# One of four weight-block sums of each tile pair moved from VectorE to GpSimd

**Trace summary.** The page is one execution under the profiler, slowest core; times in us unless marked ns, Lnnn a source line. Parts: engine busy times, 40 slices in busy tenths (PEclk is TensorE's granted clock), DMA queues, the critical chain, the costliest instruction groups (busy, mean ns, idle before and its releaser), DMA issues. The chain is left out here.

```text
span 3579.7 us, 78806 instructions
## 1 busy us (share of the span) xinstructions
PE 3373.9 (94%) x31594; PEld 3184.0 (89%) x31594; DVE 2386.7 (67%) x4004; ACT 1496.6 (42%) x2772; POOL 520.9 (15%) x672
## 2 busy tenths in 40 slices
PE   6999999888899989999999999988898998999999
PEld 6999998768878889999999999987697887999998
DVE  6949687644655567949687787865454554688593
ACT  5535443342333344525454454433313333455353
POOL 2101203300122202101110011061002221021010
PEclk9999999999999999999999999999999999999999
DMA  2323333383111152323223233335721112523232
GB/s 83 96 87 92 102 99 117 119 276 120 55 40 39 34 186 80 94 84 95 86 86 91 88 95 110 89 112 166 271 83 41 39 48 67 160 80 93 85 91 84
DMA packets 530514, 354.81 MB, mean 99 GB/s; under 512 B 38242, under 2 KB 479501, under 8 KB 529395
## 3 DMA queue, kind: packets, MB, share of 16 engines
q1 hardware_dynamic: 502688, 328.72, 30.0%
q10 hardware_dynamic: 27474, 21.22, 2.0%
HBM read 321.34 MB, written 28.51 MB: 98 GB/s over the span
## 5 line engine op out<-in xcount | busy, mean ns | idle before, releaser
L246 DVE TENSOR_TENSOR slot_lo<-block,slot_hi 128x512 fp32r<-128x512 f32 (+1 forms) x540 | 371.2, 688 | 272.1 <-ACT slot_hi L235 271.0
L235 ACT ACTIVATE slot_hi<-block 128x512 fp32r<-128x512 f32 (+1 forms) x540 | 333.7, 618 | 420.8 <-PE dense L595 257.5
L593 PE MATMUL dense<-ffn_a_hi,slot_hi 128*128 128x288 f32 x1408 | 416.8, 296 | 0.0
L594 PE MATMUL dense<-ffn_a_lo,slot_hi 128*128 128x288 f32 x1408 | 415.4, 295 | 0.0
L595 PE MATMUL dense<-ffn_a_hi,slot_lo 128*128 128x288 f32 x1408 | 414.0, 294 | 0.0
L235 ACT ACTIVATE slot_hi<-sum 128x512 fp32r<-128x512 f32 x318 | 201.1, 632 | 284.0 <-PE dense L377 154.0
L595 PEld LDWEIGHTS dense<-ffn_a_hi,slot_lo 128*128 128x128 f32 x1408 | 265.2, 188 | 0.0
L375 PE MATMUL extra<-h_hi,slot_hi 128*128 128x288 f32 x848 | 252.4, 298 | 12.7 <-DVE proj L481 2.9
L594 PEld LDWEIGHTS dense<-ffn_a_lo,slot_hi 128*128 128x128 f32 x1408 | 264.3, 188 | 0.0
L593 PEld LDWEIGHTS dense<-ffn_a_hi,slot_hi 128*128 128x128 f32 x1408 | 263.8, 187 | 0.0
L1265 PE MATMUL dense<-h_hi,whi 128*128 128x288 f32 x768 | 258.3, 336 | 3.4 <-DVE attn_vtok L1641 3.4
(11 more groups left out here) (458 smaller groups left out, 9497.1 us busy)
## 6 DMA issues: line engine op xcount, KB each, us to landing
block<-in_ffn_w_gate_dram SPq DMA_DIRECT2D x176, 256.0 KB, 3.3
raw<-in_w_in_dram SPq DMA_DIRECT2D x76, 512.0 KB, 3.9
page<-in_cache_v_dram SPq DMA_DIRECT2D x128, 256.0 KB, 5.5
block<-in_ffn_w_down_dram SPq DMA_DIRECT2D x96, 256.0 KB, 2.8
page<-in_cache_k_dram SPq DMA_DIRECT2D x96, 256.0 KB
block<-in_ffn_w_up_dram SPq DMA_DIRECT2D x88, 256.0 KB, 3.0
block<-in_w_in_dram SPq DMA_DIRECT2D x72, 256.0 KB, 3.2
merge_gate<-gates_scratch ACTq DMA_DIRECT2D x16, 864.0 KB, 5.4
```

The source lines that it names most:

```text
L235: self.A.did(act.activation(out, tile, ACT.Copy), f"hi{key}")
L246: self.V.did(dve.tensor_tensor(lo, tile, hi.bitcast(F32), ALU.subtract), f"lo{key}")
L593: pe.matmul(o, w_hi[:, c - lo, :], self.a_hi[:, c, t], start=(c == 0), stop=False)
L594: pe.matmul(o, w_hi[:, c - lo, :], self.a_lo[:, c, t], start=False, stop=False)
```

**Starting point.**

- time, median of 3 runs: 3582.28 us (3575.75 to 3582.38)
- the profiled execution, its own time: 3581.48 us, span 3579.7 us
- TensorE busy: 3373.9 us (94%)
- VectorE busy: 2386.7 us (67%)
- ScalarE busy: 1496.6 us (42%)
- GpSimd busy: 520.9 us (15%)
- granted TensorE clock, mean: 0.981 of full speed

**Reference program.**

```python
def swiglu(h, w_gate, w_up, w_down):
    return (jax.nn.silu(h @ w_gate) * (h @ w_up)) @ w_down

for l in range(DEPTH):
    x = x + 0.5 * swiglu(rms_norm(x, W['ffn1_norm'][l]), W['ffn1_w_gate'][l], W['ffn1_w_up'][l], W['ffn1_w_down'][l])
    h = rms_norm(x, W['mix_norm'][l])
    proj = h @ W['w_in'][l]
    ...
    x = x + 0.5 * swiglu(rms_norm(x, W['ffn2_norm'][l]), W['ffn2_w_gate'][l], W['ffn2_w_up'][l], W['ffn2_w_down'][l])
```

**Change tried.** GpSimd computes T3 of each tile pair in place of VectorE, into the same tile and from the same blocks. VectorE's T1, which overwrites one of T3's inputs, now waits for GpSimd's T3, and ScalarE's copy of T3 waits on GpSimd's semaphore. GpSimd has other work in these stages: the sums of activations at the end of a stage and, in the feed-forward, one scaling of each pair after the Silu. The T3 of a pair is put into its order ahead of that scaling of the pair before.

```diff
         if made is not None:
-            act.wait_ge(self.V.sem, self.V.at(made))
+            maker, name = made
+            act.wait_ge(maker.sem, maker.at(name))
...
         elif name == "T3":
-            w.block(key, core.t3[:], made=f"t3_{p}")
+            w.block(key, core.t3[:], made=(self.G, f"t3_{p}"))
...
-        dve.wait_ge(core.block_in[1], n12)
         dve.wait_ge(core.block_in[j22], n22)
+        dve.wait_ge(core.block_in[0], n11)
+        dve.wait_ge(self.G.sem, self.G.at(f"t3_{p}"))
+        V.did(dve.tensor_tensor(raw[1][:], raw[1][:], raw[0][:], ALU.subtract), f"t1_{p}")
+
+    def sum_t3(self, pool, p):
+        core, (n11, n12, n21, n22, j22) = self.core, self.at[p]
+        pool.wait_ge(core.block_in[1], n12)
+        pool.wait_ge(core.block_in[j22], n22)
         if self.before_it(p) is not None:
-            dve.wait_ge(V.sem, V.at(f"loT3_{self.before_it(p)}"))
-        V.did(dve.tensor_tensor(core.t3[:], raw[j22][:], raw[1][:], ALU.subtract), f"t3_{p}")
-        dve.wait_ge(core.block_in[0], n11)
-        V.did(dve.tensor_tensor(raw[1][:], raw[1][:], raw[0][:], ALU.subtract), f"t1_{p}")
+            pool.wait_ge(self.V.sem, self.V.at(f"loT3_{self.before_it(p)}"))
+        self.G.did(pool.tensor_tensor(core.t3[:], core.raw_block[j22][:], core.raw_block[1][:], ALU.subtract), f"t3_{p}")
...
         if not carried:
             for q in range(4):
                 core.sums(pool, q, self.A, self.G, self.tag)
+        self.sum_t3(pool, self.first + 1)
         for p in range(self.first, self.first + 2 * HF):
             if p == self.first:
                 pool.wait_ge(self.V.sem, self.V.at(f"{self.tag}rstd1"))
+            elif p + 1 not in (self.first + HF, self.first + 2 * HF):
+                self.sum_t3(pool, p + 1)
             pool.wait_ge(self.A.sem, self.A.at(f"silu_{p}"))
             self.G.did(pool.tensor_tensor(self.sil[:], self.sil[:], core.rstd[:], ALU.mult), f"gr_{p}")
+            if p + 1 == self.first + HF:
+                self.sum_t3(pool, p + 1)
...
     def pool(self, pool, carried):
-        pass
+        for p in range(self.first + 1, self.first + self.pairs):
+            self.sum_t3(pool, p)
```

More of the change, by code:

```diff
@@ L288, in block @@
         elif name == "T1":
-            w.block(key, core.raw_block[1][:], made=f"t1_{p}")
+            w.block(key, core.raw_block[1][:], made=(self.V, f"t1_{p}"))
         elif name == "T2":
-            w.block(key, core.t2[:], made=f"t2_{p}")
+            w.block(key, core.t2[:], made=(self.V, f"t2_{p}"))
         elif name == "T3":
-            w.block(key, core.t3[:], made=f"t3_{p}")
+            w.block(key, core.t3[:], made=(self.G, f"t3_{p}"))
         else:
-            w.block(key, core.t2[:], made=f"t4_{p}")
+            w.block(key, core.t2[:], made=(self.V, f"t4_{p}"))
     def blocks(self, first, count):
```

**Effect.** The edit cost 0.91% of the run time.

The changed kernel takes 3614.53 us (median of 4 runs, 3613.24 to 3617.26) against 3581.7 us before (median of 4 runs taken with it): the ratio is 1.0091, with a 95% interval of 1.008 to 1.0103. It is slower by 32.8 us.

What follows compares the result with a forecast made beforehand. The prediction took TensorE to bound the kernel; 3.4 us won at five openings and 1 us lost at the first made -2.4 us, giving 3579.5 us, with a range of 3573 to 3585 us.

Steps and rivals of the forecast that it cites:

- VectorE works ahead and then idles until TensorE frees a slot.: First feed-forward: TensorE bounds (397.85 of 400 us busy), so taking a sum off VectorE only lengthens its idle time.
- Its time on VectorE comes free.: The sum moves to GpSimd 106 times and frees its VectorE time, counting only at the openings of stages.
- The five later openings: Stage openings where GpSimd should finish T3 long before VectorE's T1: each TensorE wait shrinks by 0.69 us, 3.4 us together.
- The first: First stage opening, GpSimd busy with its own sums until 51.43 us: T1 starts near 52.9 instead of 51.9 us, losing 1 us.
- The way to a slower time that was named: Blocks land late, VectorE waits out GpSimd's 1.4 us: 100 pairs lose 0.7 us each, about 3652 us; any slowdown over 0.2%: 0.11.

**Why the prediction was wrong.**

It forecast 3579.5 us, no change within 0.2%; measured are 3614.53 us, slower by 0.9%.

The main cause: GpSimd's sum holds up VectorE. While GpSimd adds or multiplies two SBUF tiles, a VectorE instruction with two SBUF operands that starts beside it does not get through until GpSimd's ends. In each steady feed-forward turn (the time from one tile pair to the next) GpSimd's T3 (1.3 to 1.6 us) stretched VectorE's low part of the activations from 0.76 to 1.84 us, 1.08 us, while the change took only 0.60 us off VectorE. VectorE has next to no idle time in these turns, so the turn went from 11.27 to 11.73 us, and 64 such turns make 29.6 us of the 32.8 us lost. Three runs show it. An extra GpSimd sum that nobody waits for, put into the kernel before, made the turn 0.80 us longer and the time 3639.67 us, against 3582.9 us for the kernel before beside it. With GpSimd writing zeros for about the same time in place of the sum, behind the same waits and with T1 still waiting for it, the low part of the activations was back at 0.76 us and the kernel took 3577.26 us, against 3579.45 us. With memsets of 1.7 us, longer than the real sum, the turn was still shorter (11.50 us) than with the sum. The projections show the other half: there GpSimd's T3 held VectorE up as well (a low part took 1.70 us in place of 0.69 us), but VectorE had been busy for only 57.94 of 66.91 us, and the turns stayed at 11.15 us.

The Trainium skill, page "SBUF — State Buffer", section "Who interferes with whom", says that a VectorE instruction with two SBUF inputs contends with a GpSimd instruction that reads SBUF, and not with one that only writes it. The same page of the Trainium skill, section "Summary: rules for kernel authors", has the second to issue blocked until the first finishes. This case's traces agree for GpSimd's sums and products of two tiles: 1.84 us beside the sum, 0.76 us beside the memsets, and the held instruction ends 0.56 to 0.61 us after GpSimd's. They do not agree for every GpSimd instruction that reads SBUF: beside a multiplication of one tile by a scalar, a VectorE instruction with two SBUF tiles took its usual 0.62 us (the lines stand at the end). So it is shown that the sum of two tiles holds VectorE up and that writing does not, but not that reading alone is enough.

Point by point:

- "VectorE works ahead and then idles until TensorE frees a slot." This is the step that failed. It was read from 306.66 us of busy time in 400 us, and those 400 us mix the turns of pairs with the long second products, in which VectorE has little to do. In the turns alone VectorE was busy for 64.33 of 65 us, and TensorE was equally full: the projection's turns, with the same 84 matmuls, took 11.15 us, against 11.27 us here. One stretch cut to the turns would have shown it.
- "Its time on VectorE comes free." Wrong by the main cause above, and the trace of the kernel before had it: VectorE's T4, the last of the four sums, which there runs beside GpSimd's scaling after the Silu, took 1.81 us in the median and 0.68 us at the shortest.
- The five later openings were forecast to win 0.69 us each, 3.4 us in all: TensorE's waits there fell from 9.0 to 6.0 us. The first was forecast to lose 1 us: T1 came 1.24 us later, but 0.75 us of that had arisen before T3, and TensorE waited 0.5 us longer. This part was right in kind and nearly in size, and was worth less than a tenth of what was lost.
- The way to a slower time that was named, that VectorE waits out GpSimd's sum because the blocks land late, is not what happened: T1 waited for GpSimd six times in the whole run, 11.8 us in all. It lay close behind, though. With memsets of 1.37 us in place of the sum, T1 waited 0.45 us in a turn on average, and the kernel was only 2 us faster than before (ratio 0.9988, 0.9978 to 0.9998). So, by this run, even a GpSimd sum that held nothing up would have won next to nothing here.

What stays open: with GpSimd's scaling moved to VectorE, a turn takes 11.93 us although VectorE is then idle for part of it. ScalarE waits there for VectorE's product and for T2, and VectorE for ScalarE's high parts, but which link of that circle sets the 11.93 us was not isolated. It does not touch the main cause: T3 on GpSimd costs 0.45 us per turn with that scaling on VectorE (12.38 against 11.93 us) and 0.46 us without.

**What to carry to other kernels.**

Before work is moved from one engine to another, cut a stretch to the repeated unit alone and read the busy time there; an average over unlike stages can show 77% for an engine that has no slack where it counts. Moving an elementwise sum of SBUF tiles from VectorE to GpSimd pays only if it takes GpSimd's whole duration off a place where VectorE has slack, or runs beside VectorE instructions that a trace shows are not held, such as those with an operand from PSUM; compare the shortest and the median duration of VectorE's instructions to see whether GpSimd already holds some up. The Trainium skill, page "Perfetto Trace Analysis", section "Optimizing Scalar/DVE Operations", warns that offloading between these two engines might not help; here it cost 0.9%.

**What the runs showed of the hardware.**

The hold is whole, not a slow-down in proportion: in three cases the held VectorE instruction ended 0.56 to 0.61 us after GpSimd's, whatever it had waited (0.83, 1.08 and 1.22 us longer than when alone). In the kernel before, all 76 T4 that began while GpSimd's scaling had over 0.3 us to go ended 0.54 to 0.56 us after it. In the changed kernel's first opening the first VectorE sum of two SBUF tiles, at 50.73 us, took 1.14 us in place of 0.69 us, while two reciprocals of 128x288 ran beside GpSimd's sums unhindered, in 1.95 and 1.90 us. VectorE and then GpSimd:

```profile
46.44 1.95 DVE L1402 RECIPROCAL norm_rstd<-norm_rstd 128x288 f32<-128x288 f32 x1 [3.51 <-ACT norm_rstd L1396]
...
48.92 1.90 DVE L1402 RECIPROCAL norm_rstd<-norm_rstd 128x288 f32<-128x288 f32 x1
50.73 1.14 DVE L247 TENSOR_TENSOR slot_lo<-block,slot_hi 128x512 fp32r<-128x512 f32 x1
```

```profile
47.84 0.81 POOL L1347 TENSOR_TENSOR s_raw<-s_raw 128x288 f32<-128x288 f32 x1
48.73 0.81 POOL L1349 TENSOR_TENSOR s_raw<-s_raw 128x288 f32<-128x288 f32 x1
...
50.51 0.81 POOL L1353 TENSOR_TENSOR s_raw<-s_raw 128x288 f32<-128x288 f32 x1
51.28 1.72 POOL L333 TENSOR_TENSOR sum<-block22b,block 128x512 f32<-128x512 f32 x1
```

It works in the other direction too: GpSimd's T3 at 51.28 us, behind that sum, took 1.72 us where its shortest time is 1.29 us.

Which instructions are held, and by which, is not only a matter of two SBUF operands on VectorE. In the prompt attention of the kernel before, a multiplication with one operand from PSUM (line 1277) took its usual 0.76 us in the midst of a GpSimd sum, while a multiplication of one SBUF tile by a scalar (line 1819, 128x384, 0.42 us where it was not held) was held to 1.23 us. VectorE, then GpSimd:

```profile
636.58 0.76 DVE L1277 TENSOR_TENSOR prompt_y_stage<-dense,norm_rstd 128x576 f32<-128x576 f32 x1 [1.67 <-PE dense L1267]
...
641.66 1.23 DVE L1819 TENSOR_SCALAR attn_S<-attn_S,attn_ri 128x384 f32<-128x384 f32 x1
```

```profile
635.81 1.41 POOL L1876 TENSOR_TENSOR prompt_x_tmp<-prompt_x_tmp,prompt_x_tmp 128x576 f32<-128x576 f32 x1
...
641.23 1.45 POOL L1879 TENSOR_TENSOR y<-prompt_x_tmp,proj 128x576 f32<-128x576 f32 x1
```

Nor does every GpSimd instruction that reads SBUF hold. Some 28 us earlier GpSimd multiplied one tile by a scalar, from 612.95 to 614.52 us by its recorded span. In the midst of it line 1819 took its 0.42 us, and line 1821, with two SBUF tiles, took 0.62 us, as it does when GpSimd is idle. What sets this instruction apart from GpSimd's sums was not tested. VectorE, then GpSimd:

```profile
613.47 0.42 DVE L1819 TENSOR_SCALAR attn_S<-attn_S,attn_ri 128x384 f32<-128x384 f32 x1
613.93 0.62 DVE L1821 SCALAR_TENSOR_TENSOR attn_S<-attn_S,attn_ri 128x384 f32<-128x384 f32 x1
```

```profile
612.95 1.57 POOL L1870 TENSOR_SCALAR prompt_x_tmp<-prompt_x_ext,vec_all 128x512 f32<-128x512 f32 x1 [0.17 <-POOL prompt_x_tmp L1872]
```
